# A hybrid diffusion backbone on 8 cores: ada and merge weights laid out flat by the host, and the RG-LRU square computed on ScalarE

## The chip, the cores and the metric

The kernel runs on the 8 cores of one Trainium2 chip. Each core handles 2048 tokens of width 1024 through all four layers, alone: nothing is exchanged between cores. Cores 0 to 3 take one latent sequence each, cores 4 to 7 take eight context sequences of 256 tokens each (two cores would do; 6 and 7 repeat 4 and 5). All cores run the same program on different inputs. The metric is the device time of the slowest core, in microseconds (us).

The engines are named as in the profile: PE is TensorE's matmul, PEld its weight load, DVE is VectorE, ACT is ScalarE, POOL is GpSimd, SP is SyncE. On this kernel POOL issues every load that turns f32 weights into bf16 on the way, and SP issues the loads that need no conversion.

## What is computed

Cut to what the change touches, one layer of the reference is

```python
h = rmsnorm(x, norm1_g) * (1.0 + scale1) + shift1      # shift, scale, gate: silu(c) @ ada_w + ada_b, six parts
z = h @ w_in + b_in                                    # x_r | y_r | x_f | merge gates
x_r = depthwise_conv(x_r, conv_w, conv_b)
# per direction, with r and i sigmoids of 4 head-wise projections of x_r:
log_a = -LRU_C * r * softplus(-lam);  a = exp(log_a)
mult = sqrt(-expm1(2.0 * log_a))                       # = sqrt(1 - a*a)
b = mult * (i * x)                                     # then h[t] = a[t] * h[t-1] + b[t], forward and backward
out_a = (rec * gelu(y_r)) @ w_lru_out
out_b = fourier_mix(x_f) @ w_fnet_out
x = x + gate1 * ((g_a * out_a + g_b * out_b) @ w_out)  # g_a, g_b = sigmoid of the last 2048 columns of z
x = x + gate2 * swiglu(rmsnorm(x, norm2_g) * (1.0 + scale2) + shift2)
```

after which the four layers end in one more rmsnorm.

## The kernel before, in words

Activations are kept transposed: a tile has 128 channels on the partitions and time along the row. `X` holds the residual stream in f32. Everything else lives in 15 slots of 8 KB per partition, which the stages of a layer reuse under changing names; the code calls the seven work slots `WS[0]` to `WS[6]`. Every engine runs its instructions in the order in which the Python code emits them. A tile's page remembers who last wrote and read it, and waits are emitted from that; there is no scheduler. A load split over several parts marks all its pages with the end of the last part, so a reader of the first part waits for all of them.

The stages of a layer, in program order:

- **Norm and y_r.** RMSNorm of `X` into four slots, then the GeLU branch.
- **The RG-LRU stage**, four heads of 256 channels one after the other. Per head: projection of `x_r` (8 groups of 8 matmuls), convolution by matmuls against diagonal matrices that DVE builds (`diag`, 7 per half head), then **four pairs of units**. A unit is 128 channels, one direction, 1024 time steps. For both units of a pair PE computes the gates, ACT does two Tanh from PSUM and one Exp (giving `a`); then DVE squares `a` (line 635), ACT takes Sqrt(0.25 - 0.25 a*a), and DVE forms b, three small 128x4 corrections and the scan. After the second and the fourth pair DVE adds both directions and multiplies by the GeLU branch (four 128x1024 operations, here called the merge of directions). Each unit uses one of two halves (k = 0 or 1) of the slots `W_A`, `W_IB` and `W_OM`, so the Tanh of the next pair's unit waits for the scan that read the same half.
- **The ada jobs.** The modulation of the next layer (in layer 0 also the rest of its own) is computed in small pieces inside the pairs: `ada_mini` loads 128 columns of `ada_w` (1024 rows) into one of four scratch tiles and runs 8 matmuls with one column. There are 20 such jobs in a head of layer 0, 12 in a head of layers 1 and 2, none in layer 3; 176 in all. PE runs them after the pair's gate matmuls, and after the fourth pair's jobs comes the next head's projection. Layer 0 starts with four slabs of 512 `ada_w` columns.
- **The Fourier stage.** Its slab of `w_in` and its tables.
- **The merge stage** (loop over m = 0 to 7): for 128 output channels, 28 matmuls for each of four quarters of time, with weights from `w_lru_out` (8 blocks), `w_fnet_out` (4), and two pieces of `w_in` (8 each). The weights of one m fill 3584 columns of a slot. The ring for them is `WS[6:]`, which with 15 slots is **one slot**: the weights of m + 1 can only come in as those of m are done with. The four parts are loaded by four DMAs, in the order in which a quarter uses them, each waiting only for its own pages.
- **Out projection and FFN**, with `w_out` in two slabs of 512 columns; the first goes to the same slot as the merge weights.

Lines that matter: 124 (a DMA), 138 (a matmul), 157 (an ACT operation), 163 and 170 (DVE element-wise), 181 (diagonals), 202 (the scan).

Of the kernel before, what the change touches and what calls it, by code (L numbers as in the profile page):

```python
# [9 lines left out]
AF = mybir.ActivationFunctionType  # L10
ALU = mybir.AluOpType

D = 1024
L = 4
T = 2048
NQ = 4
QW = 512
D_RNN = 1024
D_FNET = 512
# [74 lines left out]
class Builder:  # L94
# [111 lines left out]
    def build(self):  # L206
# [4 lines left out]
        pl = self.dram_in("pl", [128, L * NP])  # L211
        fg = self.dram_in("fg", [128, 8])
        h0d = self.dram_in("h0", [128, L * 2 * 8])
        misc = self.dram_in("misc", [128, 33])
        ada_w = self.dram_in("ada_w", [L, D, 6 * D])
        w_in = self.dram_in("w_in", [L, D, N_IN])
        lru_wa = self.dram_in("lru_wa", [L, 2, 4, 256, 256])
        lru_wx = self.dram_in("lru_wx", [L, 2, 4, 256, 256])
        w_lru_out = self.dram_in("w_lru_out", [L, D_RNN, D])
        w_fnet_out = self.dram_in("w_fnet_out", [L, D_FNET, D])  # L220
        w_out = self.dram_in("w_out", [L, D, D])
        ffn_w_in = self.dram_in("ffn_w_in", [L, D, 2 * D_FF])
        ffn_w_out = self.dram_in("ffn_w_out", [L, D_FF, D])
# [43 lines left out]
        slots_b = [s.bitcast(BF16) for s in slots]  # L267
        spg = [[Page() for _ in range(8)] for _ in range(nslot)]
        slot_dsem_sw = [self.new_dma_sem("slotsw%d" % i) for i in range(nslot)]
        slot_dsem_hw = [self.new_dma_sem("slothw%d" % i) for i in range(nslot)]  # L270
# [8 lines left out]
        def bv(s, c0=0, c1=2 * T):  # L279
            pgs = spg[s][(c0 * 2) // 1024:((c1 * 2 - 1) // 1024) + 1]  # L280
            return TT(slots_b[s][:, c0:c1], pgs)
# [9 lines left out]
        def slab3(s, K, ncols, k, c0, c1):  # L291
            return bv(s, k * ncols + c0, k * ncols + c1)
# [24 lines left out]
        def bk(i, c0=0, c1=QW):  # L317
            return TT(PS[:, i, c0:c1], [bpg[i]])

        DR = lambda ap: TT(ap, [])  # L320
# [3 lines left out]
        pool = self.pool  # L324
# [55 lines left out]
        def load_slab(q, s, parts):  # L380
            allp = []
            slot_dsem = slot_dsem_sw if q is self.pool else slot_dsem_hw
            for (c0, K, ncols, dap) in parts:
                pgs = spg[s][(c0 * 2) // 1024:(((c0 + K * ncols) * 2 - 1) // 1024) + 1]
                view = slots_b[s][:, c0:c0 + K * ncols].rearrange("p (k n) -> p k n", k=K)
                self.dma(q, TT(view, pgs), DR(dap), slot_dsem[s])
                allp += pgs
            ds = slot_dsem[s]
            for pg_ in allp:
                pg_.w = (ds[2], ds[0], ds[1], None)  # L390

        def wslab(W2d, k0, K, c0, ncols):
            return W2d[k0 * 128:(k0 + K) * 128, c0:c0 + ncols].rearrange("(k p) n -> p k n", p=128)

# [89 lines left out]
        scr_b = [t.bitcast(BF16) for (t, _) in scr]  # L484
        scr_dsem = [self.new_dma_sem("scr%d" % i) for i in range(len(scr))]

        def ada_mini(l, bmod, j0, j1):
            for j in range(j0, j1):
                i = j % len(scr)
                pg = scr[i][1]  # L490
                view = scr_b[i][:, 0:1024].rearrange("p (k n) -> p k n", k=8)
                self.dma(pool, TT(view, [pg]), DR(wslab(ada_w[l], 0, 8, j * 128, 128)), scr_dsem[i])
                for k in range(8):
                    self.mm(bk(bmod, j, j + 1), TT(scr_b[i][:, k * 128:(k + 1) * 128], [pg]),
                            TT(csb[:, k:k + 1], [csb_pg]), k == 0, k == 7)

        for l in range(nl):
            mod, mod_pg = modt[l]
            sc, sc_pg = sct[l]
            if l == 0:  # L500
                ring = Ring(WS[:4])
                bmod = bank()
                self.reserved.add(bmod)
                bmod0 = bmod
                for g in range(4):
                    s = ring.next()
                    load_slab(pool, s, [(0, 8, QW, wslab(ada_w[l], 0, 8, g * QW, QW))])
                    for jj in range(4):
                        j = g * 4 + jj
                        for k in range(8):  # L510
                            self.mm(bk(bmod, j, j + 1), slab3(s, 8, QW, k, jj * 128, (jj + 1) * 128),
                                    TT(csb[:, k:k + 1], [csb_pg]), k == 0, k == 7)
                ada_finish(l, bmod, 0)
            modc = lambda i: TT(mod[:, i:i + 1], [mod_pg])
# [4 lines left out]
            for g in range(2):  # L519
                s = ring.next()  # L520
# [19 lines left out]
            for hd in range(4):  # L540
# [57 lines left out]
                for pi in range(4):  # L598
                    pair = unit_list[2 * pi:2 * pi + 2]
                    binfo = []  # L600
                    for ui, (cc, d, hv, th) in enumerate(pair):
# [4 lines left out]
                        k = self.unit_ctr % 2  # L606
# [24 lines left out]
                    for ui, (cc, d, hv, th) in enumerate(pair):  # L631
                        k = binfo[ui]
                        Ak = fv(W_A, k * 1024, (k + 1) * 1024)
                        Ok = fv(W_OM, k * 1024, (k + 1) * 1024)
                        self.v_tt(Ok, Ak, Ak, ALU.mult)
                    for ui, (cc, d, hv, th) in enumerate(pair):
                        k = binfo[ui]
                        Ok = fv(W_OM, k * 1024, (k + 1) * 1024)
# [98 lines left out]
            ring = Ring(WS[6:])  # L737
            for m in range(8):
                s = ring.next()
                load_slab(pool, s, [(0, 8, 128, wslab(w_lru_out[l], 0, 8, m * 128, 128)),  # L740
                                    (1024, 4, 128, wslab(w_fnet_out[l], 0, 4, m * 128, 128)),
                                    (1536, 8, 128, wslab(w_in[l], 0, 8, 2 * D_RNN + D_FNET + m * 128, 128)),
                                    (2560, 8, 128, wslab(w_in[l], 0, 8, 2 * D_RNN + D_FNET + D + m * 128, 128))])
                for q in range(NQ):
                    ba_ = bank()
                    for k in range(8):
                        self.mm(bk(ba_), bv(s, k * 128, (k + 1) * 128), bchunk(RG[k // 2], k % 2, q), k == 0, k == 7)
                    bb_ = bank()
                    for k in range(4):
                        self.mm(bk(bb_), bv(s, 1024 + k * 128, 1024 + (k + 1) * 128), bchunk(FO[k // 2], k % 2, q), k == 0, k == 3)  # L750
                    bga = bank()
                    for k in range(8):
                        self.mm(bk(bga), bv(s, 1536 + k * 128, 1536 + (k + 1) * 128), hq(k, q), k == 0, k == 7)
                    bgb = bank()
                    for k in range(8):
                        self.mm(bk(bgb), bv(s, 2560 + k * 128, 2560 + (k + 1) * 128), hq(k, q), k == 0, k == 7)
                    ga = sm(scr[(q % 2) * 2])
                    gb = sm(scr[1 + (q % 2) * 2])
                    self.activation(ga, bk(bga), AF.Sigmoid, bias=plv(l, P_BIN + 20 + m, 1))
                    self.activation(gb, bk(bgb), AF.Sigmoid, bias=plv(l, P_BIN + 28 + m, 1))  # L760
                    self.v_tt(ga, ga, bk(ba_), ALU.mult)
                    self.v_tt(gb, gb, bk(bb_), ALU.mult)
                    self.v_tt(bchunk(MG[m // 2], m % 2, q), ga, gb, ALU.add)
# [180 lines left out]
```

How the kernel before makes its waits and increments, by code:

```python
    def wait(self, ev):  # L56
        if ev is None:
            return
        key, h, val, src = ev
        if self.is_pe and src is self:
            return
        if self.waited.get(key, 0) >= val:
            return
        self.e.wait_ge(h, val)
        self.waited[key] = val
# [11 lines left out]
    def done(self, ins, reads, writes, inc=True):  # L77
        if inc:
            self.n += 1
            ins.then_inc(self.sem, 1)
            ev = (self.name, self.sem, self.n, self)
        else:
            ev = (self.name, self.sem, self.n + 1, self)
        for t in reads:
            for p in t.pages:
                p.rs.append(ev)
        for t in writes:
            for p in t.pages:
                p.w = ev
                p.rs = []
        return ev
# [114 lines left out]
    def build(self):  # L206
# [622 lines left out]
                                self.mm(bk(b), slab3(ss, 11, 256, j % 11, mm_ * 128, (mm_ + 1) * 128),  # L829
                                        bv(ACTS[col // 4096], col % 4096, col % 4096 + QW), j == 0, j == NJ - 1)
                            ssq_flush(1)
                            self.v_stt(xv(m, q), bk(b), modc(40 + m), xv(m, q), ALU.mult, ALU.add)
                            ssq_accum(self.ssq_next[q], m, q)
                ssq_flush(0)
        osem = self.new_dma_sem("out")
        rmsnorm_to(None, None, None, WS[0], final=True, osem=osem, ssq=self.ssq_next)
        self.dma(sp, DR(nsd), sm((nst, ns_pg)), osem)
        sp.e.wait_ge(osem[0], osem[1])
        return nc
```

## Time and profile before

| | |
|---|---|
| median of 2 runs | 6105.88 us (6102.32 to 6109.44) |
| the profiled execution | 6109.44 us; span of the slowest core (core 0) 6108.4 us |
| spans of the other cores | 6072.7 to 6098.2 us |
| PE busy | 4640.3 us (76%) |
| DVE busy | 2146.7 us (35%) |
| ACT busy | 1816.2 us (30%) |
| POOL busy | 517.1 us (8%), of which nearly all is issuing DMAs |
| DMA of the cast queue (q0) | 553920 packets, 255.89 MB written |
| mean granted clock of core 0 | 0.877 |

A busy share is over the whole span. The stages have different limits, so it says little about a single wait. In a timeline, a row gives start, length, engine, line, operation and shapes; a bracket gives the idle time before it and what ended that.

### The profile page before, as it was taken

How to read it: one execution, taken by the hardware profiler on the slowest of the kernel's cores; microseconds unless marked ns; L12 is line 12 of the kernel's file. 1: busy time of each engine (PE TensorE's matmuls, PEld its weight loads, DVE VectorE, ACT ScalarE, POOL GpSimd, SP SyncE). 2: the span in 40 equal slices, each digit the busy share in tenths (PEclk: the TensorE clock that was granted, in tenths of full speed). 3: DMA queues.
4: the chain of work that ended last, by engine and by line, in shares of the span. 5: the costliest groups of instructions: out<-in, count | busy, mean ns of one | idle time of the engine just before them, and what ended most of it. 6: DMA issues, size and time to landing. Idle time of an engine off the chain costs nothing.

```text
span 6108.4 us, 63889 instructions; the slowest of 8 cores (6072.7 to 6108.4 us)
## 1 busy us (share of the span) xinstructions
PE 4640.3 (76%) x21743; PEld 2041.5 (33%) x22176; DVE 2146.7 (35%) x2860; ACT 1816.2 (30%) x2292; POOL 517.1 (8%) x599
## 2 busy tenths in 40 slices
PE   3654977899864597889984568879996447877997
PEld 1222433344321243334432223334442113333443
DVE  2466122411347512331126642242113763124113
ACT  3454011311356401231146521132115551113111
POOL 2121000000001001000001100000000000010000
PEclk9766988899887798989987779889998778988998
DMA  6465722455424363255424455234531104424454
GB/s 114 42 60 61 220 27 32 62 73 70 52 28 45 63 195 31 26 77 80 67 33 42 45 126 130 25 55 61 81 52 26 13 11 154 91 25 62 68 79 90
DMA packets 597868, 411.79 MB, mean 67 GB/s; under 512 B 309424, under 2 KB 559408, under 8 KB 596528
## 3 DMA queue, kind: packets, MB, share of 16 engines
q0 software_dynamic: 553920, 255.89, 34.1%
q1 hardware_dynamic: 43632, 151.78, 7.5%
q8 instruction: 186, 3.05, 0.2%
q14 instruction: 130, 1.06, 0.1%
HBM read 654.82 MB, written 8.65 MB: 109 GB/s over the span
## 4 chain that ended last, share of the span: by engine, by line
PE 67%; DVE 14%; DMA 7%; issue 7%; ACT 4%; POOL 1%; DVEq 0%; another core or an unknown queue 0%; ACTq 0%; POOLq 0%; SPq 0%
PE ps_all L138 67%; DVE slot L163 5%; DMA slot<-w_in 4%; DVE slot L202 4%; ACT slot L157 3%; DMA scr<-ada_w 2%; DVE slot L170 1%; DVE scr L163 1%; DMA slot<-ada_w 1%; DVE diag L181 1%; DMA slot<-w_out 1%; ACT L157 1%; DVE X L170 0%; DMA slot<-tab 0%; POOL slot L124 0%
## 5 line engine op out<-in xcount | busy, mean ns | idle before, releaser
L138 PE MATMUL ps_all<-slot 128*128 128x512 bf16 x18284 | 4363.3, 396 | 1038.6 <-ACT slot L157 558.6
L138 PEld LDWEIGHTS ps_all<-slot 128*128 128x128 bf16 x18688 | 1860.5, 101 | 3462.5 <-issue 1461.1
L163 DVE TENSOR_TENSOR slot<-slot 128x1024 f32<-128x1024 f32 (+1 forms) x384 | 464.7, 1224 | 335.4 <-ACT slot L157 308.7
L163 DVE TENSOR_TENSOR slot<-scr,ps_all 128x512 bf16<-128x512 f32 x352 | 241.5, 688 | 957.6 <-PE ps_all L138 940.2
L157 ACT ACTIVATE slot<-ps_all,plt 128x512 bf16<-128x512 f32 x448 | 304.0, 687 | 882.6 <-PE ps_all L138 810.0
L157 ACT ACTIVATE scr<-ps_all 128x512 f32<-128x512 f32 x352 | 209.8, 597 | 958.6 <-PE ps_all L138 956.7
L163 DVE TENSOR_TENSOR scr<-scr,ps_all 128x512 f32<-128x512 f32 x256 | 175.7, 688 | 786.5 <-ACT scr L157 786.5
L170 DVE SCALAR_TENSOR_TENSOR X<-ps_all,mod,X 128x512 f32<-128x512 f32 x256 | 192.3, 751 | 730.0 <-PE ps_all L138 724.6
L157 ACT ACTIVATE scr<-ps_all,plt 128x512 f32<-128x512 f32 x256 | 175.6, 688 | 832.6 <-PE ps_all L138 832.5
L157 ACT ACTIVATE scrb<-X 128x512 bf16<-128x512 f32 x272 | 171.2, 629 | 845.6 <-DVE X L170 791.8
L157 ACT ACT_TABLE_LOAD x151 | 193.7, 1283 | 559.0 <-PE ps_all L138 345.9
L189 DVE CAST slot<-ps_all 128x512 bf16<-128x512 f32 x192 | 121.5, 685 | 543.5 <-PE ps_all L138 543.5
L202 DVE TENSOR_TENSOR_SCAN slot<-slot 128x1024 f32<-128x1024 f32 x128 | 297.1, 2321 | 18.8 <-DVE slot L163 7.4
L157 ACT ACTIVATE slot<-ps_all,der 128x1024 f32<-128x1024 f32 x256 | 271.2, 1111 | 51.2 <-PE ps_all L138 31.9
L124 POOL DMA_DIRECT2D scr<-ada_w x176 | 154.6, 887 | 942.0 <-PE ps_all L138 861.9
L138 PE MATMUL ps_all<-slot,diag 128*128 128x1 bf16 (+3 forms) x1387 | 161.9, 263 | 83.0 <-DVE diag L181 80.5
L157 ACT ACTIVATE slot<-scr,mod,sc 128x512 bf16<-128x512 f32 x256 | 183.3, 801 | 117.1 <-DVE scr L163 117.0
L124 POOL DMA_DIRECT2D slot<-ffn_w_in x96 | 84.1, 878 | 1384.4 <-PE ps_all L138 1382.1
L138 PE MATMUL ps_all<-csb,scr 128*128 128x1 bf16 x1408 | 49.8, 165 | 189.0 <-DMA scr<-ada_w 188.8
L181 DVE TENSOR_SCALAR diag<-identf,plt 128x128 bf16<-128x128 f32 x128 | 37.7, 294 | 393.2 <-PE ps_all L138 382.7
L157 ACT ACTIVATE slot<-slot,der 128x1024 f32<-128x1024 f32 x128 | 158.4, 1237 | 0.1
L124 POOL DMA_DIRECT2D slot<-w_in x96 | 84.7, 884 | 869.0 <-PE ps_all L138 517.7
(47 smaller groups left out, 1354.7 us busy)
## 6 DMA issues: line engine op xcount, KB each, us to landing
slot<-tab SPq DMA_DIRECT2D x256, 512.0 KB, 5.5
slot<-ffn_w_in POOLq DMA_DIRECT2D x80, 1024.0 KB, 11.8
scr<-ada_w POOLq DMA_DIRECT2D x176, 256.0 KB, 6.7
slot<-ffn_w_out POOLq DMA_DIRECT2D x64, 704.0 KB, 9.1
slot<-w_in POOLq DMA_DIRECT2D x64, 256.0 KB, 5.4
slot<-w_in POOLq DMA_DIRECT2D x24, 512.0 KB, 6.6
X<-xT SPq DMA_DIRECT2D x8, 1024.0 KB, 21.4
slot<-w_in POOLq DMA_DIRECT2D x8, 1024.0 KB, 12.9
```

Source lines behind the costliest of these rows:

```text
L124: ins = q.e.dma_start(out=out_t.ap, in_=in_t.ap)
L138: ins = pe.e.matmul(ps.ap, lhsT=lhsT.ap, rhs=rhs.ap, start=start, stop=stop)
L157: ins = e.e.activation(out=out.ap, in_=in_.ap, func=func, **kw)
L163: ins = e.e.tensor_tensor(out=out.ap, in0=in0.ap, in1=in1.ap, op=op)
L170: ins = e.e.scalar_tensor_tensor(out=out.ap, in0=in0.ap, scalar=scalar.ap if isinstance(scalar, TT) else scalar, in1=in1.ap, op0=op0, op1=op1)
L181: ins = e.e.tensor_scalar(out=out.ap, in0=in0.ap, scalar1=a1, scalar2=None, op0=op0)
L189: ins = e.e.tensor_copy(out=out.ap, in_=in_.ap)
L202: ins = e.e.tensor_tensor_scan(out=out.ap, data0=d0.ap, data1=d1.ap, initial=(initial.ap if initial is not None else 0.0), op0=ALU.mult, o ...
```

## The change

It does two things. First, the host lays out two sets of weights in the order in which a tile holds them: `aw` has a block of 128 rows by 1024 contiguous values for each 128 columns of `ada_w`, and `mw` has, for each layer and m, 128 rows by 3584 values with the four parts of the merge weights side by side. The kernel loads an `aw` block, or all of an `mw` block, by one DMA with one contiguous run per partition. The four slabs at the start of layer 0 become 16 DMAs. Bytes, matmuls and their order stay the same. Second, the square of `a` goes from DVE to ACT, as an activation with the function Square.

```diff
+        def load_flat(q, s, parts):
+            allp = []
+            slot_dsem = slot_dsem_sw if q is self.pool else slot_dsem_hw
+            for (c0, ncols, dap) in parts:
+                pgs = spg[s][(c0 * 2) // 1024:(((c0 + ncols) * 2 - 1) // 1024) + 1]
+                self.dma(q, TT(slots_b[s][:, c0:c0 + ncols], pgs), DR(dap), slot_dsem[s])
+                allp += pgs
+            ds = slot_dsem[s]
+            for pg_ in allp:
+                pg_.w = (ds[2], ds[0], ds[1], None)
...
-                view = scr_b[i][:, 0:1024].rearrange("p (k n) -> p k n", k=8)
-                self.dma(pool, TT(view, [pg]), DR(wslab(ada_w[l], 0, 8, j * 128, 128)), scr_dsem[i])
+                self.dma(pool, TT(scr_b[i][:, 0:1024], [pg]), DR(awd[l * 48 + j]), scr_dsem[i])
...
-                    load_slab(pool, s, [(0, 8, QW, wslab(ada_w[l], 0, 8, g * QW, QW))])
+                    load_flat(pool, s, [(jj * 1024, 1024, awd[l * 48 + g * 4 + jj]) for jj in range(4)])
...
-                        self.v_tt(Ok, Ak, Ak, ALU.mult)
+                        self.activation(Ok, Ak, AF.Square)
...
-                load_slab(pool, s, [(0, 8, 128, wslab(w_lru_out[l], 0, 8, m * 128, 128)),
-                                    (1024, 4, 128, wslab(w_fnet_out[l], 0, 4, m * 128, 128)),
-                                    (1536, 8, 128, wslab(w_in[l], 0, 8, 2 * D_RNN + D_FNET + m * 128, 128)),
-                                    (2560, 8, 128, wslab(w_in[l], 0, 8, 2 * D_RNN + D_FNET + D + m * 128, 128))])
+                load_flat(pool, s, [(0, 3584, mwd[l * 8 + m])])
```

ACT in the first pairs of a head, before (the rows with `ps_all,der` are the Tanh, the one with `slot,der` is the Exp, `q25t` is the Sqrt):

```order
15 L157 ACTIVATE slot<-ps_all,der 128x1024 x2
16 L157 ACTIVATE slot<-slot,der 128x1024
17 L157 ACTIVATE slot<-ps_all,der 128x1024 x2
18 L157 ACTIVATE slot<-slot,der 128x1024
19 L157 ACTIVATE slot<-slot,q25t 128x1024 x2
20 L157 ACTIVATE slot<-ps_all,der 128x1024 x2
```

and of the change:

```order
15 L157 ACTIVATE slot<-ps_all,der 128x1024 x2
16 L157 ACTIVATE slot<-slot,der 128x1024
17 L157 ACTIVATE slot<-ps_all,der 128x1024 x2
18 L157 ACTIVATE slot<-slot,der 128x1024
19 L157 ACTIVATE slot<-slot 128x1024 x2
20 L157 ACTIVATE slot<-slot,q25t 128x1024 x2
21 L157 ACTIVATE slot<-ps_all,der 128x1024 x2
```

Two operations (the Squares) now stand between the second Exp and the first Sqrt; DVE has lost two in front of its first `L170` of each pair.

POOL in the merge stage, the first two blocks of eight and what follows the last (the `-` rows repeat for each m):

```order
-L124 DMA slot<-w_lru_out 128x8x128
-L124 DMA slot<-w_fnet_out 128x4x128
-L124 DMA slot<-w_in 128x8x128 x2
-L124 DMA slot<-w_lru_out 128x8x128
-L124 DMA slot<-w_fnet_out 128x4x128
-L124 DMA slot<-w_in 128x8x128 x2
+L124 DMA slot<-mw 128x3584 x8
 L124 DMA slot<-w_out 128x8x512 x2
```

Four issues for each m have become one, which covers all the pages of the slot that the four covered.

## Rows read from the trace of the kernel before

**Rows 1.** The page, chain that ended last, by line; and its row of table loads.

```profile
PE ps_all L138 67%; DVE slot L163 5%; DMA slot<-w_in 4%; DVE slot L202 4%; ACT slot L157 3%; DMA scr<-ada_w 2%; DVE slot L170 1%; DVE scr L163 1%; DMA slot<-ada_w 1%; DVE diag L181 1%; DMA slot<-w_out 1%; ACT L157 1%; DVE X L170 0%; DMA slot<-tab 0%; POOL slot L124 0%
...
L157 ACT ACT_TABLE_LOAD x151 | 193.7, 1283 | 559.0 <-PE ps_all L138 345.9
```

**Rows 2.** Timeline of ACT, layer 1, head 0, second and third pair (start, length).

```profile
1752.40 1.28 ACT L157 ACT_TABLE_LOAD   x1
1753.70 2.19 ACT L157 ACTIVATE slot<-slot,q25t 128x1024 f32<-128x1024 f32 x2
...
1766.95 1.24 ACT L157 ACTIVATE slot<-slot,der 128x1024 f32<-128x1024 f32 x1
1771.26 1.28 ACT L157 ACT_TABLE_LOAD   x1 [3.07 <-DVE slot L163]
1772.56 1.15 ACT L157 ACTIVATE slot<-slot,q25t 128x1024 f32<-128x1024 f32 x1
```

**Rows 3.** Timeline of DVE, the same pairs.

```profile
1752.49 1.23 DVE L163 TENSOR_TENSOR slot<-slot 128x1024 f32<-128x1024 f32 x1 [2.01 <-ACT slot L157]
...
1755.02 1.23 DVE L163 TENSOR_TENSOR slot<-slot 128x1024 f32<-128x1024 f32 x1 [0.17 <-DVE slot L170]
...
1762.50 2.35 DVE L202 TENSOR_TENSOR_SCAN slot<-slot 128x1024 f32<-128x1024 f32 x1
...
1765.04 7.29 DVE L163 TENSOR_TENSOR slot<-slot 128x1024 f32<-128x1024 f32 x6
...
1773.81 1.23 DVE L163 TENSOR_TENSOR slot<-slot 128x1024 f32<-128x1024 f32 x1 [0.35 <-ACT slot L157]
```

**Rows 4.** Groups of instructions, ACT: busy, mean ns of one | idle before.

```profile
L157 ACT ACTIVATE slot<-ps_all,plt 128x512 bf16<-128x512 f32 x448 | 304.0, 687 | 882.6 <-PE ps_all L138 810.0 <-DVE slot L163 72.3
...
L157 ACT ACTIVATE slot<-ps_all,der 128x1024 f32<-128x1024 f32 x256 | 271.2, 1111 | 51.2 <-PE ps_all L138 31.9 <-DVE slot L202 17.3 <-DVE slot L163 1.1
...
L157 ACT ACTIVATE scrb<-X 128x512 bf16<-128x512 f32 x272 | 171.2, 629 | 845.6 <-DVE X L170 791.8 <-PE ps_all L138 27.4 <-DMA X<-xT 26.4
```

**Rows 5.** Timeline of DVE, the second diagonals of heads 1, 3; 4, 7; 12, 15.

```profile
301.50 1.47 DVE L181 TENSOR_SCALAR diag<-identf,plt 128x128 bf16<-128x128 f32 x4 [13.29 <-PE ps_all L138]
...
508.78 1.47 DVE L181 TENSOR_SCALAR diag<-identf,plt 128x128 bf16<-128x128 f32 x4 [13.91 <-PE ps_all L138]
...
1718.41 0.28 DVE L181 TENSOR_SCALAR diag<-identf,plt 128x128 bf16<-128x128 f32 x1 [67.53 <-PE ps_all L138]
...
2011.31 1.47 DVE L181 TENSOR_SCALAR diag<-identf,plt 128x128 bf16<-128x128 f32 x4 [8.45 <-PE ps_all L138]
...
4694.54 1.47 DVE L181 TENSOR_SCALAR diag<-identf,plt 128x128 bf16<-128x128 f32 x4 [68.36 <-PE ps_all L138]
...
4980.50 1.47 DVE L181 TENSOR_SCALAR diag<-identf,plt 128x128 bf16<-128x128 f32 x4 [6.68 <-PE ps_all L138]
```

**Rows 6.** Timeline of POOL and PE at the end of head 0, layer 1.

```profile
1784.50 3.52 POOL L124 DMA_DIRECT2D scr<-ada_w  x4
...
1792.47 0.35 PE L138 MATMUL ps_all<-csb,scr 128*128 128x1 bf16 x8 [9.22 <-DMA scr<-ada_w]
...
1796.94 0.35 PE L138 MATMUL ps_all<-csb,scr 128*128 128x1 bf16 x8 [1.09 <-DMA scr<-ada_w]
```

**Rows 7.** Timeline of POOL and PE, merge stage of layer 1 to `w_out`.

```profile
2401.55 25.70 PE L138 MATMUL ps_all<-slot 128*128 128x512 bf16 x110 [8.42 <-DMA slot<-w_in]
...
2427.80 0.88 POOL L124 DMA_DIRECT2D slot<-w_in  x1 [0.83 <-PE ps_all L138]
...
2433.63 26.72 PE L138 MATMUL ps_all<-slot 128*128 128x512 bf16 x110 [6.37 <-DMA slot<-w_in]
...
2535.50 4.90 PE L138 MATMUL ps_all<-slot 128*128 128x512 bf16 x11 [9.37 <-DMA slot<-w_out]
```

**Rows 8.** Timeline of PE on core 1, its first use of `w_out` in layer 1.

```profile
2525.08 2.29 PE L138 MATMUL ps_all<-slot 128*128 128x512 bf16 x5 [8.80 <-DMA slot<-w_out]
```

**Rows 9.** Windows: length, busy of PE, PEld, DVE, ACT, POOL, clock, DMA share, GB/s written.

```profile
2326.00:2333.60 7.60, 2.23 (x11) 0.80 (x9) 2.07 (x3) 1.38 (x2) 1.85 (x3) 0.94 1.28 121
2529.00:2534.00 5.00, 0.00 (x0) 0.00 (x0) 0.00 (x0) 0.00 (x0) 0.00 (x0) 0.67 1.20 194
...
1784.00:1797.00 13.00, 0.76 (x19) 0.68 (x20) 10.23 (x14) 6.16 (x6) 5.51 (x7) 0.50 1.21 111
```

More of the change, by code:

```diff
@@ L214, in build @@
         misc = self.dram_in("misc", [128, 33])
-        ada_w = self.dram_in("ada_w", [L, D, 6 * D])
+        awd = self.dram_in("aw", [L * 48, 128, 1024])
+        mwd = self.dram_in("mw", [L * 8, 128, 3584])
         w_in = self.dram_in("w_in", [L, D, N_IN])
@@ L218, in build @@
         lru_wx = self.dram_in("lru_wx", [L, 2, 4, 256, 256])
-        w_lru_out = self.dram_in("w_lru_out", [L, D_RNN, D])
-        w_fnet_out = self.dram_in("w_fnet_out", [L, D_FNET, D])
         w_out = self.dram_in("w_out", [L, D, D])
@@ L510, in build @@
                         for k in range(8):
-                            self.mm(bk(bmod, j, j + 1), slab3(s, 8, QW, k, jj * 128, (jj + 1) * 128),
+                            self.mm(bk(bmod, j, j + 1), bv(s, jj * 1024 + k * 128, jj * 1024 + (k + 1) * 128),
                                     TT(csb[:, k:k + 1], [csb_pg]), k == 0, k == 7)
@@ L897, with blk @@
     fgp = np.ascontiguousarray(_pc(final_g))
-    shared = {"pl": plp, "fg": fgp, "ada_w": f32(ada_w), "w_in": f32(w_in), "lru_wa": f32(lru_wa), "lru_wx": f32(lru_wx),
-              "w_lru_out": f32(w_lru_out), "w_fnet_out": f32(w_fnet_out), "w_out": f32(w_out),
+    ada_w = f32(ada_w)
+    w_in = f32(w_in)
+    aw = np.ascontiguousarray(np.transpose(ada_w.reshape(L, 8, 128, 48, 128), (0, 3, 2, 1, 4))).reshape(L * 48, 128, 1024)
+    def blk(W, c0):
+        K = W.shape[1] // 128
+        return np.transpose(W[:, :, c0:c0 + 1024].reshape(L, K, 128, 8, 128), (0, 3, 2, 1, 4))
+    mw = np.concatenate([blk(f32(w_lru_out), 0), blk(f32(w_fnet_out), 0), blk(w_in, 2 * D_RNN + D_FNET),
+                         blk(w_in, 2 * D_RNN + D_FNET + D)], axis=3)
+    mw = np.ascontiguousarray(mw).reshape(L * 8, 128, 3584)
+    shared = {"pl": plp, "fg": fgp, "aw": aw, "mw": mw, "w_in": w_in, "lru_wa": f32(lru_wa), "lru_wx": f32(lru_wx),
+              "w_out": f32(w_out),
               "ffn_w_in": f32(ffn_w_in), "ffn_w_out": f32(ffn_w_out), "cs": cs}
```

## The prediction, made before the changed kernel was run

> **What bounds the kernel now.** I read the chain of waits first. PE's matmuls make 67% of it; the rest is DVE, ACT and a few loads [rows 1]. So a change counts only where PE stands still, and it touches two such places: the RG-LRU stage, where ACT and DVE pass work to each other, and the merge stage, where PE waits for weights in every block. Then I read the timelines of both.
>
> In the RG-LRU stage the reader is to see a loop of two engines. In an ordinary pair ACT ends its second Exp at 1752.40, loads the Sqrt's table at once, and starts the Sqrt at 1753.70; DVE squares the second unit meanwhile and starts the product with the Sqrt at 1755.02 [rows 2, 3]. That is 2.62 us in which ACT and DVE work side by side and end within a quarter of a microsecond of each other. From that product on, DVE is alone up to its second scan's end (1762.50 + 2.35 = 1764.85), and only then can ACT begin the next pair's second unit. The third pair is different: DVE comes from merging the directions, so its row of 7.29 us holds four merge operations and the two squares, ACT's table load waits 3.07 us for the first square, and the product starts at 1773.81, 8.96 us after the scan's end [rows 2, 3].
>
> At a head's end PE waits for the ada jobs before it may project the next head: POOL issues at 1784.50, the third job's matmul starts at 1796.94, 12.4 us later [rows 6]. What this costs is seen from the distance between heads. Layer 3, which has no ada jobs, takes (4980.50 - 4694.54) / 3 = 95.3 us a head; layer 1, with 12, takes (2011.31 - 1718.41) / 3 = 97.6; layer 0, with 20, takes (508.78 - 301.50) / 2 = 103.6 [rows 5]. So the jobs cost 2.3 us a head in layer 1 and 8.3 in layer 0. The rest of their 12.4 us is hidden, since DVE's last scans and merges take nearly as long.
>
> In the merge stage PE waits about 6.4 us before nearly every block of eight, and 8.4 before the fifth [rows 7]. The last of a block's four loads is issued at 2427.80, and PE starts 5.8 us later; the other three went ahead as PE freed their pages. Over these loads 121 GB/s are written; over the first `w_out` slab, whose runs are four times as long, 194 [rows 9].
>
> **The change, part by part.**
>
> *Square on ACT.* There are 64 pairs. A Square of 512 columns takes 0.629 us, and 512 more columns cost ACT 1.111 - 0.687 = 0.424 [rows 4]: 1.05 us each, some 2.0 for two with their overlap. No row has this very operation; the Sqrt, which takes a bias from memory, took 2.19 for two [rows 2] and is the upper end, 1.9 the lower. Both Squares now stand before the table load, as the order of ACT shows, and nothing hides them, because DVE has nothing else to do. From the Exp's end to the product it is 2.0 + 1.30 (the load, 1752.40 to 1753.70) + 1.25 (from the Sqrt's start to the product, 1772.56 to 1773.81) = 4.55 us, where 2.62 stood: **+1.93 us**. The two squares that DVE loses (the first ran while DVE waited for ACT anyway) give nothing, since ACT is last.
> In the third pair the Squares need not wait for DVE. ACT's Exp ends at 1768.19, so the product could start at 1772.74. DVE's four merges end near 1765.04 + 4 x 1.22 = 1769.9, and one operation more is done by 1771.2, so ACT is last there too: 1772.74 against 1773.81, **-1.07 us**. Per head 3 x 1.93 - 1.07 = 4.7, and for 16 heads **+76 us** (70 to 88). At a head's end this is on the path in full: in layer 3 the next diagonals, and in every layer the Fourier stage, wait for DVE's last merge.
>
> The Trainium skill says the same by rule: ScalarE: Activation LUTs, Rules for kernel authors, wants multiplications on VectorE. Its reason (bf16 speed) isn't this case's; the rows are f32, and one operation costs about the same on either engine.
>
> *The ada blocks.* Same bytes, 1024 pieces become 128. Four jobs write 1.05 MB; at 111 GB/s [rows 9] that is 9.4 us, at the slab's 194 it is 5.4, so the third job lands about 3.0 us sooner. Besides, PE's last gate matmuls of a head come only 2 x 1.93 - 1.07 = 2.8 us later and DVE's end 4.7 later, which covers 1.9 us more. In layer 1 both together (4.9) exceed the 2.3 us that there are to win: 3 x 2.3 = 7 us. In layer 0, with five jobs behind each other, 5.0 + 1.9 = 6.9 of 8.3; as there are four scratch tiles and the fifth load waits for one, I take 6 for each of three boundaries: 18. Together **-25 us** (-11 if only the cover counts, -32 if all is won). In layer 2 the distance has hardly anything left, in layer 3 nothing. The jobs inside the pairs are hidden, and more so with longer pairs. The first slabs of layer 0 move the same bytes beside the loads of X: 0.
>
> *The merge blocks.* One load covers all pages, so it is issued only after a block's last matmul; the head start of three of four loads is lost, and long runs must make up for it. The nearest row is `w_out`: one load after the same last matmul, 9.37 us of waiting on core 0 and 8.80 on core 1, for 1.05 MB in longer runs [rows 7, 8]. The block has 0.92 MB, which at 194 GB/s takes 4.7 us, not 5.4, so 8.1 to 8.7; I take 8.2, since the same instructions on core 1 show what an undisturbed load takes. Against 6.4: +1.8 us, on three blocks before and three after the fifth in four layers: 24 x 1.8 = **+43 us**. The fifth's wait was 8.4 already, and the first block's slot is free before PE is; both 0. The lower end is that runs of 3584 columns go so much faster that the wait stays (0); a gain would need the load to land 5.8 us after its issue, and 4.7 of these are bytes. The upper end is the pieces' own rate: 0.92 MB at 121 GB/s is 7.6 us, 2.9 more than 4.7: +70.
>
> The Trainium skill has the rule against this merge load: Perfetto Trace Analysis, DMA Optimizations, says that splitting loads lets some start sooner; by this trace the split one waits 6.4 us and the whole one 8.8 to 9.4.
>
> **The sum.** 6109.4 (the profiled execution) + 76 - 25 + 43 = 6203. That execution was 3.6 us above the median of the two runs, so the forecast is **6200 us**, 1.5% over 6105.9. What this measurement can tell from no change is about 2%, so 6228 and 5984 are the bounds.
>
> **The rivals.**
>
> 1. *The merge load lands late (slower).* One mechanism: on the slowest core the single load meets another core's and takes its turn. For it: core 0 waited 9.37 for `w_out` where core 1 waited 8.80, and every core now sends the same large load in the same stage. Against it: the cores are some 10 us apart (2535.50 and 2525.08), more than such a load takes. At a wait of 10 us: 24 x 1.8 more, 6243. It decides from a wait of 9.4 on.
> 2. *The merge load is as fast as its pieces.* DMA: Bandwidth & Descriptors in the Trainium skill, Anatomy of one DMA, fits 2.0 us plus the bytes at 436 GB/s. For 1.84 MB read as f32 that is an estimate of 6.2 us, with 0.5 before the issue a wait of 6.75: +8 instead of +43. By that rule `w_out` (2.1 MB read) would have landed in 6.8 us, and the trace doesn't agree: 8.8. Without the page the mechanism is that the fixed part of a load is smaller for few long runs than for 1024 shorter ones. With a wait of 6.75: 6165.
> 3. *DVE is the bound, and the Square's move is a gain.* If each pair lost DVE's two squares of 1.22 us, 64 x 2.4 = 157: 6109 - 157 - 25 = 5927 or so. Only the third pair speaks for it, where DVE's queue is full; in the others DVE waited 2.01 us for ACT just before its square [rows 3].
> 4. *Square asks for a table of its own.* 64 x 1.28 = 82 us more, 6282. Against it: 151 loads in all [rows 1], of which 128 belong to the pairs, and 272 Squares run elsewhere with the 23 left.
>
> **Chances.** The forecast 0.57, rival 1 0.25, rival 2 0.12, rival 3 0.03, rival 4 0.03. Slower by over 2% is rivals 1 and 4 and a little of the forecast's own spread: 0.30. Faster by over 2% is rival 3: 0.03. Within 2%: 0.67. The range is 6145 to 6255: below, rival 2 with all of the ada waits won and the cheaper Squares; above, rival 1 with Squares of 2.19.
>
> **What would show it.** Two Squares of 1.0 to 1.1 us between the Exp and the table load, with DVE idle until the product; 151 table loads as before; some 4.7 us more from head to head in layer 3 (95.3 to 100), and about the same distance in layers 1 and 2; layer 0 near 102. In the merge stage waits of about 8.2 us, each with one issue before it. The prediction fails if these waits are below 7 or above 9.4, if the third pair isn't shorter, or if PE still waits for ada jobs after DVE's merge in layer 1.

## The result and the profile after

The changed kernel is 1.05% slower: ratio 1.0105, 95% interval 1.0072 to 1.0137, which is clear of 1 but by the 2% bound no change. The profiled execution took 6176.07 us (slowest core 6175.0), and four more of its executions 6171.3 to 6178.9, inside the forecast range of 6145 to 6255. The median of all 14 executions, 6547.07 us, is outside it: in the nine others one die or both were granted a lower TensorE clock (0.75 to 0.85 against 0.88), as happened to the kernel before too, and the ratio and the comparisons below leave those out, unless they name the clock.

The slowest core moved by 66.6 us, from 6108.4 to 6175.0. The mean of the eight cores moved by 81.9, from 6086.9 to 6168.8. Before, core 0 stood 21.5 us above the mean, now the slowest stands 6.2 above it. By stage, the mean over the cores of the two profiled executions, in us; the RG-LRU stage is counted from a layer's first Tanh to DVE's last merge of directions, the merge stage from its first Sigmoid to the first matmul with `w_out`:

| | before | after | difference |
|---|---|---|---|
| RG-LRU stage, layer 0 | 383.1 | 392.5 | +9.4 |
| layer 1 | 361.5 | 372.1 | +10.6 |
| layer 2 | 361.9 | 373.4 | +11.5 |
| layer 3 | 362.3 | 380.2 | +17.9 |
| merge stages, all four | 1035.5 | 1069.7 | +34.2 |
| everything else | 3582.6 | 3580.8 | -1.8 |

The profiled execution of before was a quick one. Over 56 groups of four cores (one die in one execution, each of its cores granted 0.872 or more) the kernel before has a mean of 6095.7 us, not 6086.9, and over 18 such groups the changed kernel has 6166.9. So the change costs some 71 us, and the table's sum of 82 is too high. Some 3 us of the excess sit in layer 0, where three other kernels with the same code in that stage (e3_merge, e7_rev, e9_warm) took 386.0 to 387.2 us; in layers 1 to 3 such kernels agree within about 2 us.

The chain of waits shows the new hands. DVE's element-wise line fell from 5% to 2%, ACT's rose from 3% to 6%, and the 4% of `w_in` are now `mw`; the table loads are still 151 (against [rows 1]):

```profile
PE ps_all L138 67%; ACT slot L157 6%; DMA slot<-mw 4%; DVE slot L202 3%; DVE slot L163 2%; DMA scr<-aw 1%; DVE scr L163 1%; DMA slot<-w_in 1%; DMA slot<-aw 1%; DMA slot<-tab 1%; DVE diag L181 1%; DMA slot<-w_out 1%; DVE X L170 0%; DVE slot 
...
L157 ACT ACT_TABLE_LOAD x151 | 193.7, 1283 | 504.7 <-PE ps_all L138 330.0
```

ACT in the second and third pair of layer 1, head 0 (timeline of core 5, the slowest now; answers to [rows 2]):

```profile
1760.73 1.24 ACT L157 ACTIVATE slot<-slot,der 128x1024 f32<-128x1024 f32 x1
1761.87 1.99 ACT L157 ACTIVATE slot<-slot 128x1024 f32<-128x1024 f32 x2
1763.88 1.28 ACT L157 ACT_TABLE_LOAD   x1
1765.17 2.19 ACT L157 ACTIVATE slot<-slot,q25t 128x1024 f32<-128x1024 f32 x2
...
1779.83 2.00 ACT L157 ACTIVATE slot<-slot 128x1024 f32<-128x1024 f32 x2
```

and DVE there (answers to [rows 3]):

```profile
1766.42 1.23 DVE L163 TENSOR_TENSOR slot<-slot 128x1024 f32<-128x1024 f32 x1 [6.35 <-ACT slot L157]
...
1774.24 2.35 DVE L202 TENSOR_TENSOR_SCAN slot<-slot 128x1024 f32<-128x1024 f32 x1
...
1776.78 5.01 DVE L163 TENSOR_TENSOR slot<-slot 128x1024 f32<-128x1024 f32 x4
...
1784.39 1.23 DVE L163 TENSOR_TENSOR slot<-slot 128x1024 f32<-128x1024 f32 x1 [1.46 <-ACT slot L157]
```

The two Squares take 1.99 us between the Exp and the table load. DVE waits 6.35 us for ACT before the product, where it had waited 2.01 before the square. From the Squares' start (1761.87), where the table load's start stood before, to the product it is 4.55 us; in the third pair, from the scan's end (1776.59) to the product 7.80, where 8.96 stood.

PE in the merge stage (timeline of core 5, answers to [rows 7]):

```profile
2449.84 26.10 PE L138 MATMUL ps_all<-slot 128*128 128x512 bf16 x112 [8.04 <-DMA slot<-mw]
2483.96 26.10 PE L138 MATMUL ps_all<-slot 128*128 128x512 bf16 x112 [8.03 <-DMA slot<-mw]
```

and POOL there:

```profile
2442.34 0.53 POOL L124 DMA_DIRECT2D slot<-mw  x1 [33.50 <-PE ps_all L138]
```

One issue, 0.54 us after the block's last matmul, and PE starts 7.5 us after it. The whole stage on core 5 (windows; the columns are length, busy of PE, PEld, DVE, ACT, POOL, granted clock, DMA share and GB/s), before and after:

```profile
2259.00:2517.10 258.10, 203.98 (x870) 87.88 (x869) 66.09 (x96) 43.85 (x64) 25.43 (x30) 0.89 0.29 30
2286.70:2555.80 269.10, 200.93 (x870) 87.23 (x868) 66.06 (x96) 43.90 (x64) 5.49 (x9) 0.90 0.17 29
```

PE stands still for 14 us more in it, but its matmuls take 3 us less. Over all cores and layers its waits for the merge weights grew by 43 us (183.4 to 226.7), and the matmuls of a block took 26.1 us, not 26.5, so the stages grew by 34. The matmuls are shorter by their clock alone: within blocks the mean granted clock is 0.931, not 0.919, and a block's length times its granted clock is 24.3 us in every one of the 224 blocks of either profile.

### The profile page after: what moved, and what is told of

Its sections match the earlier page's. It is cut to its first block, busy times and chain, and to the rows that moved or that the text cites. A ratio compares the mean times of both kernels' runs of the same rounds, so it can differ in the third digit from the quotient of the medians.

```text
span 6175.0 us, 64238 instructions; the slowest of 8 cores (6161.3 to 6175.0 us)
## 1 busy us (share of the span) xinstructions
PE 4670.7 (76%) x22176; PEld 2037.4 (33%) x22176; DVE 1995.5 (32%) x2732; ACT 1935.7 (31%) x2420; POOL 369.5 (6%) x515
## 4 chain that ended last, share of the span: by engine, by line
PE 67%; DVE 9%; issue 9%; DMA 8%; ACT 6%; POOL 0%; DVEq 0%; ACTq 0%; SPq 0%; POOLq 0%
PE ps_all L138 67%; ACT slot L157 6%; DMA slot<-mw 4%; DVE slot L202 3%; DVE slot L163 2%; DMA scr<-aw 1%; DVE scr L163 1%; DMA slot<-w_in 1%; DMA slot<-aw 1%; DMA slot<-tab 1%; DVE diag L181 1%; DMA slot<-w_out 1%; DVE X L170 0%; DVE slot L170 0%; ACT L157 0%
## 5 line engine op out<-in xcount | busy, mean ns | idle before, releaser
L163 DVE TENSOR_TENSOR slot<-slot 128x1024 f32<-128x1024 f32 (+1 forms) x256 | 310.7, 1224 | 371.6 <-ACT slot L157 353.5
L170 DVE SCALAR_TENSOR_TENSOR X<-ps_all,mod,X 128x512 f32<-128x512 f32 x256 | 192.2, 751 | 728.8 <-PE ps_all L138 728.8
L170 DVE SCALAR_TENSOR_TENSOR slot<-slot 128x1024 f32<-128x1024 f32 x128 | 155.1, 1212 | 176.7 <-ACT slot L157 176.7
L163 DVE TENSOR_TENSOR scr<-X,slot 128x512 f32<-128x512 f32 x256 | 157.7, 680 | 0.4
L181 DVE TENSOR_SCALAR diag<-identf,plt 128x128 bf16<-128x128 f32 x128 | 36.7, 287 | 371.0 <-PE ps_all L138 360.3
```

The costliest lines, as they stand in the source:

```text
L163: ins = e.e.tensor_tensor(out=out.ap, in0=in0.ap, in1=in1.ap, op=op)
L170: ins = e.e.scalar_tensor_tensor(out=out.ap, in0=in0.ap, scalar=scalar.ap if isinstance(scalar, TT) else scalar, in1=in1.ap, op0=op0, op1=op1)
L181: ins = e.e.tensor_scalar(out=out.ap, in0=in0.ap, scalar1=a1, scalar2=None, op0=op0)
```

## The experiments

Stage times below are means over cores 0 to 3, where nothing else is said; before has there 1469.3 us in its four RG-LRU stages and 1037.6 in its merge stages, the changed kernel 1518.5 and 1069.0. Each comes from one profiled execution. Kernels with the same RG-LRU code as before (e3_merge, e4_split, e7_rev) have 1469.2 to 1475.5 in these stages, and kernels with its merge code 1034.2 to 1043.3, so differences of a few us say little. All kernels are edits of the kernel before, unless said otherwise.

Whole kernels say more, where there are several executions. Their means over groups of four cores, chosen as above:

| kernel | groups of four | mean, us | lowest and highest | against before |
|---|---|---|---|---|
| before | 56 | 6095.7 | 6083.7, 6119.4 | |
| after | 18 | 6166.9 | 6163.1, 6169.2 | +71.2 |
| e1_square | 14 | 6146.2 | 6141.1, 6153.6 | +50.5 |
| e2_ada | 12 | 6085.6 | 6077.6, 6092.8 | -10.1 |
| e3_merge | 12 | 6127.6 | 6123.1, 6131.5 | +31.9 |
| e4_split | 16 | 6061.1 | 6055.8, 6083.5 | -34.6 |
| e5_best | 7 | 6036.3 | 6028.0, 6049.9 | -59.4 |
| e10_best_warm | 8 | 6035.5 | 6028.8, 6047.8 | -60.2 |
| e12_best_warm26 | 6 | 6022.9 | 6018.2, 6027.2 | -72.8 |

### The change taken apart

**e1_square**, the Square alone:

```diff
-                        self.v_tt(Ok, Ak, Ak, ALU.mult)
+                        self.activation(Ok, Ak, AF.Square)
```

> The kernel before with the Square on ACT alone. Theory (two Squares stand in front of the Sqrt's table load, the third pair of a head gains): per head 4.2 to 4.7 us more between the first Tanh and the last merge of directions, in every layer, so 16 x 4.3 = 69 us over the four RG-LRU stages, less 5 to 10 where the later end of DVE covers the wait for ada jobs; merge stage and the rest unchanged; mean over the cores about +62 us. Rival (DVE is the bound and is relieved): RG-LRU stages shorter. Rival (the flat ada blocks are what shortened the head ends): then here layers 1 and 2 show the full 17 us a layer, as layer 3 does.

Measured: ratio 1.0058 (1.0007 to 1.0108). RG-LRU stages 1529.1 (+60), by layer +18, +12, +12 and +18; merge stages 1037.2. So DVE was not the bound, and the first rival is out. In layers 1 and 2 a third of the cost is covered at the heads' ends although their ada blocks are as before, so the second rival is out too. In the whole kernel the Square costs 50.5 us, less than the 60 of these profiles; which stages make up for the rest was not looked into.

**e2_ada**, the ada weights flat alone, as in the change's diff.

> The kernel before with the ada weights flat alone. Theory: the RG-LRU stages of layers 0 to 2 get shorter, layer 3 stays; some 6 us each in layers 1 and 2 and 8 to 15 in layer 0, -20 to -25 us in the mean of the cores. Rival (ada loads are hidden behind DVE's last scans anyway): within 5 us of before. In both the merge stages stay at 258 us, or less if smaller traffic helps them.

Measured: ratio 0.9949 (0.9829 to 1.0069), which doesn't tell it from no change. RG-LRU stages 1463.8: -1.8, -3.3 and -1.7 in layers 0, 1 and 2, +1.5 in layer 3. The theory of -20 to -25 fell. So did the rival's "within 5 us": -5.5 in this profile is near it, but the means of the whole kernels differ by 10.1 us, with a standard error under 2. The merge stages did not gain (1043.3). The flat blocks are worth about the same beside the Square: the changed kernel has 10.6 us less in the RG-LRU stages than e1_square, 7.7 of it in layer 0.

**e3_merge**, the merge weights in one flat load alone, as in the change's diff.

> The kernel before with the merge weights in one flat load per block alone. Theory: the wait before a block goes from 6.4 to 8.0 us, except before the first and the fifth; merge stages +9 us each (258 to 267), all else unchanged, +36 us in the mean of the cores. Rival (the longer wait of the changed kernel came from something else, such as the RG-LRU stage's new timing): merge stages as before.

Measured: ratio 1.0016 (0.9937 to 1.0094). Merge stages 1069.8 (+32), RG-LRU stages 1469.2, unchanged. Its wait before a block, 8.3 us, is the changed kernel's.

The three parts add up. Each taken alone in the whole kernel: 50.5 - 10.1 + 31.9 = 72.3 us, against 71.2 for the change.

### Why the flat merge load is slower

**e4_split**, flat weights, four loads in the old order:

```diff
-                load_flat(pool, s, [(0, 3584, mwd[l * 8 + m])])
+                load_flat(pool, s, [(0, 1024, mwd[l * 8 + m][:, 0:1024]), (1024, 512, mwd[l * 8 + m][:, 1024:1536]),
+                                    (1536, 1024, mwd[l * 8 + m][:, 1536:2560]), (2560, 1024, mwd[l * 8 + m][:, 2560:3584])])
```

(against e3_merge).

> The kernel before, with the merge weights laid out flat but still loaded by four DMAs in the old order, each a contiguous run of 1024 or 512 values per partition. Theory (what was lost is the head start of three of the four loads, and long runs by themselves are quicker): the wait before a block falls below 6.4, to 4.5 to 5.5 us, and the merge stage to 243 to 252 us, -25 to -60 us in all. Rival (runs hardly matter, a load's fixed part does): the wait stays at 6.2 to 6.6 us and the stage at 258.

**e7_rev**, e4_split with the last part's load issued first, so that all four wait for the last matmul.

> As e4_split (four loads with long runs), but the load of the last part is issued first, so that all four wait for the block's last matmul. Theory (the changed kernel lost the head start, and long runs alone are not worth it): with the head start taken away, the four loads wait as long as the one load did or a little longer for their three more issues: 8.0 to 9.5 us before a block, merge stage 267 to 278 us. Rival (one big load is slow by itself, for being one): below 7 us and under 260.

**e8_rev_strided**, the kernel before with its four short-run loads in that order.

> The kernel before with the load of the last merge part issued first: short runs and no head start. Theory: short runs without the head start are the worst of the four combinations, 10 to 12 us before a block, merge stage 282 to 300 us; the difference to e7_rev is what long runs are worth when nothing hides the loads, that to before what the head start is worth. Rival (runs don't matter): same as e7_rev.

Measured, as PE's wait before a block (24 waits a core, without the first and the fifth block of a layer; range of the four cores' means), and the merge stages' sum:

| | loads begin as pages come free | all after the last matmul |
|---|---|---|
| short runs | before: 6.1 to 6.4 us, 1037.6 | e8_rev_strided: 9.4 to 9.7 |
| long runs, four loads | e4_split: 5.5 to 5.6, 1006.9 | e7_rev: 8.1, 1069.2 |
| long runs, one load | | after: 8.1; e3_merge: 8.3 |

All of e8_rev_strided ran at a granted clock of 0.77, so only its waits for loads are read, not its stages. These hardly depend on the clock: in e4_split's profile cores 4 to 7, granted 0.80, wait 5.3 to 5.5 us, and cores 0 to 3, at 0.88, 5.5 to 5.6. The waits of e4_split (4.5 to 5.5 expected) and e7_rev (8.0 to 9.5) came about as expected; e8_rev_strided's are below its 10 to 12. Four loads after the last matmul wait as long as the one (timelines of POOL and PE, e7_rev, core 1):

```profile
2435.67 2.12 POOL L124 DMA_DIRECT2D slot<-mw  x4 [32.09 <-PE ps_all L138]
...
2443.02 12.32 PE L138 MATMUL ps_all<-slot 128*128 128x512 bf16 x48 [7.89 <-DMA slot<-mw]
```

and with the head start (e4_split, core 1) three of the four are out before the last, and PE waits 2.2 us less:

```profile
2431.19 0.53 POOL L124 DMA_DIRECT2D slot<-mw  x1 [26.89 <-PE ps_all L138]
2432.05 0.53 POOL L124 DMA_DIRECT2D slot<-mw  x1 [0.34 <-issue]
2433.78 0.53 POOL L124 DMA_DIRECT2D slot<-mw  x1 [1.20 <-PE ps_all L138]
2435.50 0.53 POOL L124 DMA_DIRECT2D slot<-mw  x1 [1.20 <-PE ps_all L138]
2440.66 4.85 PE L138 MATMUL ps_all<-slot 128*128 128x512 bf16 x11 [5.70 <-DMA slot<-mw]
```

So the head start is worth 2.6 us a block with long runs and 3.3 with short ones; long runs are worth 0.7 with it and 1.4 without. The change gave the first for the second. e4_split's ratio is 0.9926 (0.9875 to 0.9978). The table leaves out the fifth block of a layer, whose wait also fell, from 8.6 us to 5.5; that is 12 us in four layers, so some 12 of the 31 us that e4_split gains in its merge stages come from there.

### Why the flat ada blocks gave so little, and what layer 3 hides

**e6_noload**, without the loads of the ada jobs:

```diff
-                self.dma(pool, TT(view, [pg]), DR(wslab(ada_w[l], 0, 8, j * 128, 128)), scr_dsem[i])
...
-                    self.mm(bk(bmod, j, j + 1), TT(scr_b[i][:, k * 128:(k + 1) * 128], [pg]),
+                    self.mm(bk(bmod, j, j + 1), sm((onesb, ones_pg)),
```

It leaves out the modulation, so its results are not the reference's.

> The kernel before without the loads of the 176 small ada jobs (their matmuls stay and take the constant tile of ones instead, so the modulation is not computed). It shows what there is to win at the heads' ends. Theory (layer 3's 95 us a head contain a cold PE: it projects early, idles some 9 us for the diagonals, and convolves at half the clock): with no job to wait for, PE also idles in layers 0 to 2, and their heads come to layer 3's 361 to 363 us a stage and not below. Rival (the ada loads cost what the forecast took, and layer 3 has no cost of its own): layers 0 to 2 fall to 361 too, but the clock and the length of the convolution stay as with jobs (4.3 us for 44 matmuls). What tells them apart is the convolution's length, 6 us or more against 4.3.

Measured (eight cores): RG-LRU stages 360.3, 358.5, 362.1 and 363.0, against 383.1, 361.5, 361.9 and 362.3 before. All there is to win is 23 us in layer 0 (26 against the other kernels with the same stage), 3 in layer 1 and nothing in layer 2. Layers 0 and 1 come out below layer 3, which the theory had not; in layer 0 the convolution stays at 4.3 us. In layer 1 PE now waits for the diagonals, and the convolution is slow (timeline of PE, core 1):

```profile
1781.30 5.86 PE L138 MATMUL ps_all<-slot,diag 128*128 128x512 bf16 x44 [2.31 <-DVE diag L181]
...
1876.25 5.83 PE L138 MATMUL ps_all<-slot,diag 128*128 128x512 bf16 x44 [4.28 <-DVE diag L181]
```

where the first 44 matmuls of a head's convolution take 4.3 us before, when the jobs had held up the projection and PE went from it into the convolution without a pause. The wait for the jobs and the slow convolution stand in for each other. The kernel before shows the same by itself (medians over the heads' ends of all cores): in layer 2 the convolution starts 2.5 us after the diagonals and in layer 3 0.6, and from its start to the head's first Tanh it is 16.3 us in layer 2 and 18.6 in layer 3.

**e9_warm**, the kernel before, with 44 extra matmuls there in layer 3 (their result is not used):

```diff
+                if l == 3 and hd > 0:
+                    b = bank()
+                    for r in range(44):
+                        self.mm(bk(b), slab3(W_SL, 8, 256, r % 8, 0, 128), hq(r % 8, 0), r == 0, r == 43)
```

> The kernel before with 44 extra matmuls between projection and convolution in heads 1 to 3 of layer 3; their result is not used. PE has some 9 us of idleness there, and they take 9.5 at full clock. Theory of the cold PE: the convolutions of these heads take 4.3 us instead of 6, the RG-LRU stage of layer 3 falls from 362 to about 353 us (3 us a head). Rival (the clock isn't the cause): stage at 362 or a little above.

Measured (eight cores): stage 364.3, not 353. The convolution did take 4.3 us, but the extra matmuls ended late: it started 4.1 us after the diagonals, not 0.6. The time fell to the rival, the mechanism did not; so it was tried with fewer.

**e5_best**, flat weights, merge weights in four loads, and the Square on ACT in the third pair only (the diff shows the Square; the rest is e4_split with the ada part of the change):

```diff
-                        self.v_tt(Ok, Ak, Ak, ALU.mult)
+                        if pi == 2:
+                            self.activation(Ok, Ak, AF.Square)
+                        else:
+                            self.v_tt(Ok, Ak, Ak, ALU.mult)
```

> Flat ada and merge weights, the merge weights still in four loads, and the Square on ACT only in the third pair of each head, where DVE is busy with the merge of directions. Theory: merge stages -31 us as measured with four flat loads, ada -5, third pairs 16 x 0.9 = -14: about -50 us against before in the mean of the cores, ratio 0.992. Rival (the third pair's gain is given back in the fourth, because DVE's scans set the pace there): -36 us.

**e10_best_warm**, e5_best with the 44 extra matmuls of e9_warm.

> The kernel of e5_best with the extra matmuls of e9_warm. Theory of the cold PE: 9 us less than e5_best, all of it in layer 3's RG-LRU stage; ratio to before 0.990. Rival: equal to e5_best within 2 us.

**e11_third**, the kernel before with that Square alone.

> The kernel before with the Square on ACT in the third pair of each head alone. Theory: that pair gets 0.9 us shorter and the others stay, so 16 x 0.9 = 14 us less in the RG-LRU stages, somewhat less (8 to 12) where PE is still waited for at the heads' ends of layers 0 to 2; merge stages unchanged. Rival (Square on ACT costs in any pair): RG-LRU stages longer by 10 us or more.

**e12_best_warm26**, e10_best_warm with 26 in place of 44.

> e10_best_warm with 26 extra matmuls in place of 44. In e10 the extra matmuls ran on for 3.5 us after the diagonals were ready, which took what the warm convolution gave. Theory: with 26 the convolution still takes 4.3 us and starts less than 1.5 us after the diagonals, so layer 3's RG-LRU stage falls by 4 to 6 us to about 355, and the kernel by 4 to 6 us against e5_best; ratio to before 0.990. Rival (the convolution is cold again, or the gain is lost behind it): 360 as in e5_best.

Measured: e5_best has ratio 0.9908 (0.9880 to 0.9936), RG-LRU stages 1444.4 (-25), merge stages 1005.3 (-32); in the whole kernel it gains 59 us where 50 were expected. e11_third has 1456.3 in the RG-LRU stages, -13 as expected, and 1040.6 in the merge stages: the third pair's gain is kept, and the rival that a Square costs in any pair is out. e10_best_warm: ratio 0.9904 (0.9867 to 0.9941), layer 3 at 360.8 against 359.9, its rival. e12_best_warm26 has no ratio, for want of executions. On cores 0 to 3 of its profile layer 3's stage is **350.2 us against 359.9 in e5_best**, twice the gain of 4 to 6 us that was expected. Both convolutions of a head gain, and from the first one's start to the head's first Tanh it is 16.1 us, not 20.0 (medians). Windows around a convolution in layer 3's third head, core 1 of e5_best: the 10 us before it and its own time; the columns are length, busy of PE, PEld, DVE, ACT, POOL, granted clock, DMA share and GB/s:

```profile
4807.00:4817.00 10.00, 0.04 (x1) 0.00 (x0) 8.56 (x13) 4.85 (x8) 0.87 (x1) 0.74 0.41 52
4817.10:4823.70 6.60, 6.58 (x44) 2.89 (x44) 0.00 (x0) 2.06 (x3) 0.00 (x0) 0.62 0.01 2
```

and the same of e12_best_warm26, core 1:

```profile
4802.00:4812.00 10.00, 9.60 (x45) 4.05 (x43) 8.82 (x13) 4.84 (x8) 0.00 (x0) 1.00 0.01 2
4812.20:4816.50 4.30, 4.25 (x44) 2.34 (x44) 0.00 (x0) 2.06 (x3) 0.87 (x1) 1.00 0.64 78
```

After ten idle microseconds the granted clock of the convolution is 0.62, a mixture of the levels 1.2 and 2.4 GHz, and it takes 6.6 us; behind busy ones it is 1.00, and it takes 4.3. Over the whole kernel e12_best_warm26 beats e5_best by 13 us: the highest of its six groups of four, 6027.2, is below the lowest of e5_best's seven, 6028.0. The two ran on different chips; the kernel before took 6096.0 on e5_best's and 6100.0 on e12_best_warm26's, so the chip is not the reason. 10 of the 13 us are layer 3's stage.

As for the loads, e2_ada's last jobs of a head in layer 0 show what the flat block shortens (timelines of POOL and PE, core 1). First e2_ada:

```profile
474.40 2.16 POOL L124 DMA_DIRECT2D scr<-aw  x4
479.59 0.35 PE L138 MATMUL ps_all<-csb,scr 128*128 128x1 bf16 x8 [8.12 <-DMA scr<-aw]
480.48 0.53 POOL L124 DMA_DIRECT2D scr<-aw  x1 [3.92 <-PE ps_all L138]
...
486.83 0.35 PE L138 MATMUL ps_all<-csb,scr 128*128 128x1 bf16 x8 [2.30 <-DMA scr<-aw]
```

and the kernel before:

```profile
468.81 3.52 POOL L124 DMA_DIRECT2D scr<-ada_w  x4
474.34 0.35 PE L138 MATMUL ps_all<-csb,scr 128*128 128x1 bf16 x8 [6.87 <-DMA scr<-ada_w]
475.23 0.88 POOL L124 DMA_DIRECT2D scr<-ada_w  x1 [2.90 <-PE ps_all L138]
...
483.67 0.35 PE L138 MATMUL ps_all<-csb,scr 128*128 128x1 bf16 x8 [4.21 <-DMA scr<-ada_w]
```

The first job's data are used 5.2 us after the issue, not 5.5; the fifth, whose load needs the first's tile, 6.4 after its own issue, not 8.4. Of 14.9 us from first issue to last job, 12.4 are left. Two waits in a row stay, which longer runs shorten little.

## Why the prediction was right or wrong

**The Square on ACT** was right in mechanism and nearly in size. From the Exp to the product 4.55 us were forecast and 4.55 measured; the third pair gained 1.16, with 1.07 forecast. In layer 3, where nothing covers it, the stage grew by 17.9 us for 18.9 forecast. What is covered elsewhere was put too low: with its cover the forecast had 76 - 11 = 65 us, e1_square has 59 in its RG-LRU stages (eight cores) and 50 in the whole kernel. Where the last 9 go stays open. No table load was added, so rival 4 is out. Rival 3 is out too: DVE waits longer, not shorter. (Its 5927 us left out the merge load's +43; with it the sum is 5970.)

**The merge load** was forecast at a wait of 8.2 us and measured at 8.1, and PE's waits for merge weights grew by the 43 us of the sum. **The step that failed here is that each us of waiting was counted as a us of the stage.** The stages grew by 34 (e3_merge: 32 in the whole kernel), because PE's matmuls took some 10 us less: 26.1 us a block for 26.5, at a mean granted clock of 0.931 for 0.919. In e3_merge and e7_rev, which load after the last matmul too, a block takes 25.9 and 26.1. That the loads no longer run beside the matmuls has no part in it, since a block's length times its clock is 24.3 us with and without them. The price itself was in part luck: core 1's 8.80 us for `w_out` is among the shortest of the 32 such waits (8.8 to 13.1, mean 9.4).

The reason given for the longer wait, the lost head start, is shown by the four combinations. The upper end of the term was added up wrongly: 2.9 us more in each of 24 waits are 70 us on top of the 43, 113 in all. Rival 1, the load that meets another core's, did not come: the means of the cores differ by less than 0.1 us. What the prediction held against it was no evidence, since a timeline counts from its own core's start and doesn't tell how far apart two cores are. Rival 2, a wait of 6.75 us, is out: of the 8.1 us of waiting 0.5 come before the issue and 7.6 after it. By the fit in the Trainium skill (DMA: Bandwidth & Descriptors, Anatomy of one DMA) an estimate of 6.2 would stand after the issue, and this case's traces don't agree. For `w_out` the prediction set PE's whole wait, 8.8 us, against that fit's 6.8; from the issue to PE's start it is 8.3. The hint of the Trainium skill on splitting loads (Perfetto Trace Analysis, DMA Optimizations) held: the same bytes in four loads wait 5.5 us.

**The ada term, -25 us, is the other step that failed**, though its sum came out nearly right by luck. It stood for two things, forecast at 11 us of cover from the Square and 14 from the flat blocks; the RG-LRU stages give some 15 and 10 (e1_square, and the difference of the changed kernel to it). By layer it was wrong. For layer 0, 18 us were forecast and 8.5 came (17.9 - 9.4), or about 12 if before's layer 0 is taken as the other kernels with the same code have it. The working scaled the whole queue by its rate of writing, but by the rows of e2_ada most of the first job's wait does not shrink with longer runs (5.2 us for 5.5), and the fifth job waits for two loads in a row. From e1_square to the changed kernel, PE's wait for the jobs at a head's end fell by 2.6 us in layer 0 and 1.1 in layer 1, where 5.0 and 3.0 were forecast. For layer 1, 7 were forecast and 7.3 came; for layer 2, none was forecast and 6.4 came. There the forecast took layer 3's 95.3 us a head as the distance without any cost for jobs, but layer 3 has a cost of its own, the convolution at a lower granted clock; e12_best_warm26 gets back 9.7 us of it in three heads, in e5_best's kernel. In layer 2 of the changed kernel the convolution starts 1.1 us after the diagonals, not 2.5, and still takes 4.3 us (medians); over three heads this is 4 of the 6.4 us. Alone in the whole kernel, the flat blocks are worth 10 us.

Of the signs named, the Squares' length, the table loads, the merge waits and the shorter third pair came. Heads of layer 3 grew by 4.6 us (first Tanh to first Tanh, mean of the cores), as forecast. PE's last ada job of a head in layer 1 ends some 13 us before DVE's last merge, so the sign of being wrong named for it did not come.

**The sum.** The forecast added 94 us, and by whole kernels the change costs 71. The merge load's part is 11 us too high and the Square's with its cover 15 (the forecast's 43 and 65 against 32 and 50); the flat blocks' gain, 14 against 10, takes 4 of these back. That is why 6176 came where 6200 was said. The prediction also read the profile of one execution on its slowest core, and on core 0 layer 1's RG-LRU stage took 368.5 us (mean of the cores 361.5) and layer 0's merge stage 270.6 (mean 261.0). This was no property of core 0: in the 17 further executions of before that can be compared on all eight cores, core 0 is never the slowest. So the 2.3 us a head that were read there as layer 1's cost of the jobs were mostly that execution's; by the mean of the cores, from first Tanh to first Tanh, layers 1, 2 and 3 all take 95.9 to 96.2 us a head before.

## What to carry to other kernels

Merging loads trades the time at which the first byte may be asked for against the time per byte. Where the loads refill a buffer that is being freed page by page, keep the split and lay out each part contiguously: here that turned +34 us into -31 in the merge stages. A longer wait of PE need not cost its full length, since the matmuls around it can run at a higher granted clock: 43 us of waits cost 34. Moving an operation from one engine to another in a chain that passes back and forth counts with the engine that ends last, pair by pair: the same Square costs 1.93 us in each of three pairs of a head and gains 1.16 in the other. And a stage without a wait is no baseline for the same stage with it, before one has looked at the granted clock.

## What was not expected of the hardware

- Taking away one of PE's waits may gain nothing, if PE then idles in front of the next matmuls and they run at a lower granted clock: 44 of them take 4.3 us at a granted 1.00 and 6.6 at 0.62 after ten idle microseconds.
- Issuing a load whose rows are contiguous takes POOL 0.53 us, one of eight pieces per row 0.88. In the fifth block of each merge stage POOL stood still before (4.02 us, put down to its own issuing, ahead of the row at 2395.02 in layer 1 on core 0; a wait of PE of 8.6 us where others were 6.2), and the wait is like the others with flat loads (5.5 in e4_split, with as many issues). The profile names no cause.
- Full-width f32 operations of 1024 columns cost ACT 1.05 us (Square) and DVE 1.22 us, so ACT is the cheaper engine for it, and the slower place.
